# Dilated attention on eight cores: units of 256 queries summed in PSUM, widest dilation first, denominators inverted by Ln and Exp, a third of the masks on GpSimd

**Profiler page.** The page is one execution under the profiler, slowest core; times in us unless marked ns, Lnnn a source line. Parts: engine busy times, 40 slices in busy tenths (PEclk is TensorE's granted clock), DMA queues, the critical chain, the costliest instruction groups (busy, mean ns, idle before and its releaser), DMA issues. The chain is left out here.

```text
span 4664.8 us, 66508 instructions; the slowest of 8 cores (4610.9 to 4664.8 us)
## 1 busy us (share of the span) xinstructions
PE 3874.9 (83%) x18480; PEld 1757.7 (38%) x18480; DVE 2891.7 (62%) x4925; ACT 1996.0 (43%) x3834; POOL 280.1 (6%) x382
## 2 busy tenths in 40 slices
PE   5877645556779939999957878989999799999999
PEld 2333322222334414444423434444444344444444
DVE  2333488889566626666725555655656497777774
ACT  3444423333333314333315556555565454444442
POOL 1000100000000000000001111111111000000000
PEclk9998878778889969999979999999999899999999
DMA  6475441221665675655465464444221455555544
GB/s 138 105 118 135 108 152 50 74 73 36 195 155 193 170 140 195 194 184 165 154 196 155 121 166 136 132 133 106 78 89 61 143 164 188 186 185 185 185 167 151
DMA packets 295632, 660.47 MB, mean 142 GB/s; under 512 B 26992, under 2 KB 113648, under 8 KB 290416
## 3 DMA queue, kind: packets, MB, share of 16 engines
q1 hardware_dynamic: 287392, 592.26, 39.3%
q0 software_dynamic: 7888, 63.97, 9.0%
HBM read 606.84 MB, written 154.14 MB: 163 GB/s over the span
## 5 line engine op out<-in xcount | busy, mean ns | idle before, releaser
L809 DVE SCALAR_TENSOR_TENSOR sb<-ps,sb,sb 128x511 f32<-128x511 f32 (+1 forms) x1408 | 1028.7, 744 | 630.1 <-ACT sb L755 610.7
L719 PE MATMUL ps<-sb,sb 128*128 128x512 bf16 x5632 | 1266.9, 381 | 127.5 <-DMA sb<-ffn_up_b 116.5
L1045 PE MATMUL ps<-sb,sb 128*128 128x512 bf16 x4160 | 981.0, 385 | 96.5 <-ACT sb L1219 50.6
L753 ACT ACTIVATE sb<-ps,sb 128x512 f32<-128x512 f32 x704 | 478.9, 683 | 982.9 <-PE ps L719 982.1
L719 PEld LDWEIGHTS ps<-sb,sb 128*128 128x128 bf16 x5632 | 551.4, 98 | 809.7 <-issue 160.6
L693 PE MATMUL ps<-sb,sb 128*128 128x512 bf16 x3328 | 751.0, 381 | 72.1 <-DMA sb<-l_wo_b 59.0
L1045 PEld LDWEIGHTS ps<-sb,sb 128*128 128x128 bf16 x4160 | 403.0, 99 | 564.7 <-issue 137.8
L693 PEld LDWEIGHTS ps<-sb,sb 128*128 128x128 bf16 x3328 | 326.3, 98 | 470.9 <-issue 83.6
L203 PE MATMUL ps<-sb,sb 128*128 128x512 bf16 x1600 | 376.5, 391 | 67.0 <-ACT sb L248 53.0
L523 ACT ACTIVATE sb<-ps 128x512 bf16<-128x512 f32 (+1 forms) x384 | 210.6, 551 | 383.0 <-PE ps L490 381.5
L542 DVE TENSOR_TENSOR sb<-sb,ps 128x512 f32<-128x512 f32 (+1 forms) x384 | 324.2, 844 | 9.9 <-PE ps L506 7.9
(11 more groups left out here) (102 smaller groups left out, 3266.0 us busy)
## 6 DMA issues: line engine op xcount, KB each, us to landing
sb<-ffn_up_b SPq DMA_DIRECT2D x352, 512.0 KB, 5.3
sb<-ffn_dn_b SPq DMA_DIRECT2D x128, 704.0 KB, 5.0
sb<-x2T SPq DMA_DIRECT2D x192, 256.0 KB, 4.3
sb<-xT SPq DMA_DIRECT2D x128, 256.0 KB, 7.1
x3T<-sb SPq DMA_DIRECT2D x128, 256.0 KB, 2.3
sb<-x3T SPq DMA_DIRECT2D x128, 256.0 KB, 4.8
ffn_up_b<-ffn_up_f POOLq DMA_DIRECT2D x10, 2048.0 KB, 17.8
sb<-v0p SPq DMA_DIRECT2D x32, 512.0 KB, 8.7
```

The costliest lines, as they stand in the source:

```text
L719: i = e.matmul(cx.ps[U % 5][:], self.wu[m % 4][:, kc, half * 128:(half + 1) * 128], self.xn[ti % 2][:, kc, :], start=kc == 0, stop=kc == 7)
L753: e.activation(out=self.y[m % 3][:, half, :], in_=cx.ps[U % 5][:], func=AF.Identity, scale=cw[:, self.l, j + 22 * half, 2:3])
L809: e.scalar_tensor_tensor(out=y, in0=cx.ps[U % 5][:, 0:NT - s], scalar=cw[:, l, j + 22 * half, k:k + 1], in1=y, op0=ALU.mult, op1=ALU.add). ...
L1045: m = e.matmul(cx.ps[i % 4][:], lhs(kc), rhs(kc), start=kc == 0, stop=kc == K - 1)
```

**Starting point.**

| | before |
|---|---|
| time, 3 runs | 4666.39, 4787.44, 4836.85 us (median 4787.44) |
| profiled execution | 4666.64 us |
| its span, slowest core | 4664.8 us (cores 4610.9 to 4664.8) |
| mean granted TensorE clock | 0.931 to 0.936 of full speed |
| TensorE busy | 3874.9 us (83%) |
| VectorE busy | 2891.7 us (62%) |
| ScalarE busy | 1996.0 us (43%) |
| GpSimd busy | 280.1 us (6%) |
| attention, first score to first matmul of MLP 0 | 535.9 to 1192.2 us |

**Reference program.**

```python
DILATED = ((128, 1), (512, 4), (2048, 16))

def banded_causal_attention(q, k, v, reach):   # queries m attend keys m-reach..m, in blocks of 128
    ...
    s = jnp.einsum('...nqd,...nkd->...nqk', qb, kb) * (hd ** -0.5)
    mask = (rel >= 0) & (rel <= reach) & (kpos >= 0)
    s = jnp.where(mask, s, -jnp.inf)
    m = jnp.max(s, axis=-1, keepdims=True)
    p = jnp.exp(s - m)
    den = jnp.sum(p, axis=-1, keepdims=True)
    o = jnp.einsum('...nqk,...nkd->...nqd', p, vb) / den
    lse = (m + jnp.log(den))[..., 0]
...
def dilated_attention(q, k, v):
    for window, dil in DILATED:
        split = lambda t: t.reshape(Bn, H, S // dil, dil, hd).swapaxes(2, 3)
        o, lse = banded_causal_attention(split(q), split(k), split(v), window // dil)
        ...
    wts = jax.nn.softmax(jnp.stack(lses), axis=0)
    return jnp.sum(wts[..., None] * jnp.stack(outs), axis=0)
```

**Patch.** In the attention, two neighbouring blocks of 128 queries form a unit. Its PSUM bank collects every block of keys that reaches these 256 queries (up to three), for values and denominators, so that there is one addition of 512 elements for a unit (192 in all) instead of one for a block (384). The dilations go 16, 4, 1; units of dilation 16 are copied to the accumulator, which is no longer zeroed. q, k and the accumulator have two buffers, the ring of probabilities has 10, v has one buffer for each dilation and comes in larger transfers. During dilation 1 a tile of 512 is finished as soon as its two units are added: ScalarE takes Ln and Exp(-x) of the denominators, VectorE multiplies. Every third mask is multiplied by GpSimd. The scaling of retention's output weights moves to GpSimd in MLP 0, one slab of 128 output rows for each tile. In the retention the output projection's groups are issued ahead of the gate's, so that the gate's bank is not the one that the next step's first value group takes, and cos and sin are loaded three steps earlier.

```diff
--- before.py
+++ after.py
@@ -445,176 +445,212 @@
+    LAG = 4
+    RING = 10
     def __init__(self, cx):
         A = cx.sb
         A.reset()
...
+        self.q = A.ring(2, [128, 2, S], BF16)
+        self.k = A.ring(2, [128, S], BF16)
+        self.acc = A.ring(2, [128, 2, S], F32)
+        self.v = A.ring(3, [128, 32, 2, 128], BF16)
+        self.p = A.ring(self.RING, [128, 2, 256], BF16)
+        self.o = A.ring(3, [128, NT], BF16)
         self.rc = A.ring(2, [128, NT], F32)
...
+        self.blocks = [(d, r, kb, 32 // d) for d in (16, 4, 1) for r in range(d) for kb in range(32 // d)]
+    def keys(self, n):
+        d, r, kb, nk = self.blocks[n % 96]
         k0 = r + d * 128 * kb
...
+        return slice(k0, k0 + d * 127 + 1, d)
+    def queries(self, n):
+        d, r, kb, nk = self.blocks[n % 96]
+        nq = 256 if kb + 1 < nk else 128
+        k0 = r + d * 128 * kb
+        return slice(k0, k0 + d * (nq - 1) + 1, d), nq
+    def done_with(self, n):
+        _, _, kb, nk = self.blocks[n % 96]
+        return (n + 1) // 2 if n % 2 and kb + 1 < nk else n // 2
+    def pool_masks(self, n):
+        return (n + 1) // 3
     def pe(self, e, cx):
+        def scores(n):
+            c = n // 96
+            qs, nq = self.queries(n)
+            if n % 96 == 0:
+                e.wait_ge(cx.q_in.sem(c), cx.q_in.at(c))
+                e.wait_ge(cx.k_in.sem(c), cx.k_in.at(c))
+                e.wait_ge(cx.pool_q.sem, cx.pool_q.at(4))
+            e.wait_ge(cx.act_p.sem, cx.act_p.at(n - 3))
+            e.matmul(cx.ps[n % 4][:, 0:2 * nq].rearrange("p (a n) -> p a n", a=2), self.k[c % 2][:, self.keys(n)],
+                     self.q[c % 2][:, :, qs], start=True, stop=True).then_inc(cx.pe_s.sem, 1)
+        def unit(u):
+            c, b = divmod(2 * u, 96)
+            pi = b // 32
+            out, v, m = cx.ps[4 + u % 4], self.v[pi], 2 * u
+            _, _, kb, _ = self.blocks[b]
+            if b % 32 == 0:
+                e.wait_ge(cx.v_in[pi].sem, cx.v_in[pi].at((2, 4, 4)[pi] * (c + 1)))
+            e.wait_ge(cx.dve_acc.sem, cx.dve_acc.at(u - 3))
+            e.wait_ge(cx.dve_m.sem, cx.dve_m.at(m + 2 - self.pool_masks(m + 1)))
+            e.wait_ge(cx.pool_m.sem, cx.pool_m.at(self.pool_masks(m + 1)))
+            parts = [(m, 0, 256, 0)] + ([(m - 1, 128, 256, 0)] if kb else []) + [(m + 1, 0, 128, 128)]
+            for den in range(2):
+                for k, (n, lo, hi, at) in enumerate(parts):
+                    for hh in range(2):
+                        w = cx.onespad[:, hh, :] if den else v[:, n % 32, hh, :]
+                        i = e.matmul(out[:, 256 * den + at:256 * den + at + hi - lo], w, self.p[n % self.RING][:, hh, lo:hi],
+                                     start=k == 0 and hh == 0, stop=k == len(parts) - 1 and hh == 1)
+            i.then_inc(cx.pe_o.sem, 1)
+        for n in range(384):
+            scores(n)
+            if n % 2 and n > self.LAG:
+                unit((n - self.LAG) // 2)
+        for u in range((383 - self.LAG) // 2 + 1, 192):
+            unit(u)
+    def final(self, n, lag):
+        u, odd = divmod(n - self.LAG - lag, 2)
+        c, k = divmod(u, 48)
+        if odd or u < 0 or k < 32 or k % 2 == 0:
+            return None
+        return 8 * c + (k - 33) // 2
+    def act(self, e, cx):
+        def exp(n):
+            _, nq = self.queries(n)
+            e.wait_ge(cx.pe_s.sem, cx.pe_s.at(n + 1))
+            if n >= self.RING:
+                e.wait_ge(cx.pe_o.sem, cx.pe_o.at(self.done_with(n - self.RING) + 1))
+            e.activation(out=self.p[n % self.RING][:, :, 0:nq], in_=cx.ps[n % 4][:, 0:2 * nq].rearrange("p (a n) -> p a n", a=2),
+                         func=AF.Exp, scale=0.125).then_inc(cx.act_p.sem, 1)
+        def reciprocal(f):
+            c, t = divmod(f, 8)
+            rc = self.rc[f % 2]
+            e.wait_ge(cx.dve_acc.sem, cx.dve_acc.at(48 * c + 34 + 2 * t))
+            e.wait_ge(cx.dve_at.sem, cx.dve_at.at(f - 1))
+            e.activation(out=rc[:], in_=self.acc[c % 2][:, 1, tsl(t)], func=AF.Ln).then_inc(cx.act_dl.sem, 1)
+            e.wait_ge(cx.act_dl.sem, cx.act_dl.at(f + 1))
+            e.activation(out=rc[:], in_=rc[:], func=AF.Exp, scale=-1.0).then_inc(cx.act_dr.sem, 1)
+        for n in range(384 + self.LAG + 8):
+            if n < 384:
+                exp(n)
+            f = self.final(n, 4)
+            if f is not None:
+                reciprocal(f)
+    def dve(self, e, cx):
+        def mask(n):
+            _, nq = self.queries(n)
+            p = self.p[n % self.RING][:, :, 0:nq]
+            e.wait_ge(cx.act_p.sem, cx.act_p.at(n + 1))
+            e.tensor_tensor(out=p, in0=p, in1=cx.amask2[:, :, 0:nq], op=ALU.mult).then_inc(cx.dve_m.sem, 1)
+        def add(u):
+            c, b = divmod(2 * u, 96)
+            qs, _ = self.queries(2 * u)
+            acc, ps = self.acc[c % 2][:, :, qs], cx.ps[4 + u % 4][:].rearrange("p (a n) -> p a n", a=2)
+            e.wait_ge(cx.pe_o.sem, cx.pe_o.at(u + 1))
+            if b < 32:
+                e.wait_ge(cx.dve_at.sem, cx.dve_at.at(8 * (c - 1)))
+                e.tensor_copy(out=acc, in_=ps).then_inc(cx.dve_acc.sem, 1)
+            else:
+                e.wait_ge(cx.dve_acc.sem, cx.dve_acc.at(48 * c + 16 * (b // 32)))
+                e.tensor_tensor(out=acc, in0=acc, in1=ps, op=ALU.add).then_inc(cx.dve_acc.sem, 1)
+        def divide(f):
+            c, t = divmod(f, 8)
+            e.wait_ge(cx.act_dr.sem, cx.act_dr.at(f + 1))
+            if f >= 3:
+                e.wait_ge(cx.a_out.sem(f - 3), cx.a_out.at(f - 3))
+            e.tensor_tensor(out=self.o[f % 3][:], in0=self.acc[c % 2][:, 0, tsl(t)], in1=self.rc[f % 2][:],
+                            op=ALU.mult).then_inc(cx.dve_at.sem, 1)
+        for n in range(384 + self.LAG + 12):
+            f = self.final(n, 8)
+            if f is not None:
+                divide(f)
+            if n < 384 and n % 3 != 2:
+                mask(n)
+            u, odd = divmod(n - self.LAG - 2, 2)
+            if odd and 0 <= u < 192:
+                add(u)
+    def pool(self, e, cx):
+        for q in self.q:
+            e.memset(q[64:128, 0, :], 0.0).then_inc(cx.pool_q.sem, 1)
+            e.memset(q[0:64, 1, :], 0.0).then_inc(cx.pool_q.sem, 1)
+        for n in range(2, 384, 3):
+            _, nq = self.queries(n)
+            p = self.p[n % self.RING][:, :, 0:nq]
+            e.wait_ge(cx.act_p.sem, cx.act_p.at(n + 1))
+            e.tensor_tensor(out=p, in0=p, in1=cx.amask2[:, :, 0:nq], op=ALU.mult).then_inc(cx.pool_m.sem, 1)
+    def sp(self, e, cx):
+        def load_qk(c):
+            if c >= 4:
+                return
+            e.wait_ge(cx.pe_s.sem, cx.pe_s.at(96 * (c - 1)))
+            e.dma_start(out=self.k[c % 2][:], in_=cx.d.kT0[c * 128:(c + 1) * 128, :]).then_inc(cx.k_in.sem(c), 16)
+            for hh in range(2):
+                r0 = c * 128 + 64 * hh
+                e.dma_start(out=self.q[c % 2][64 * hh:64 * hh + 64, hh, :], in_=cx.d.qT0[r0:r0 + 64, :]).then_inc(cx.q_in.sem(c), 16)
+        def load_v(c, pi):
+            if c >= 4:
+                return
+            d = (16, 4, 1)[pi]
+            e.wait_ge(cx.pe_o.sem, cx.pe_o.at(48 * (c - 1) + 16 * (pi + 1)))
+            cols = slice(c * 256, (c + 1) * 256)
+            if d == 16:
+                dst = self.v[pi][:].rearrange("p (r k) h e -> p r k (h e)", r=16)
+                for kb in range(2):
+                    src = cx.d.v0p[2048 * kb:2048 * kb + 2048, cols].rearrange("(j r) e -> j r e", r=16)
+                    e.dma_start(out=dst[:, :, kb, :], in_=src).then_inc(cx.v_in[pi].sem, 16)
+            else:
+                dst = self.v[pi][:].rearrange("p k h e -> p k (h e)")
+                for r in range(4):
+                    src = cx.d.v0p[r:S:4, cols] if d == 4 else cx.d.v0p[1024 * r:1024 * r + 1024, cols]
+                    e.dma_start(out=dst[:, 8 * r:8 * r + 8, :],
+                                in_=src.rearrange("(k j) e -> j k e", j=128)).then_inc(cx.v_in[pi].sem, 16)
+        load_qk(0)
+        for pi in range(3):
+            load_v(0, pi)
         for c in range(4):
...
+            load_qk(c + 1)
+            load_v(c + 1, 0)
+            load_v(c + 1, 1)
+            for t in range(NTILES):
+                f = 8 * c + t
+                e.wait_ge(cx.dve_at.sem, cx.dve_at.at(f + 1))
+                e.dma_start(out=cx.d.abT[c * 128:(c + 1) * 128, tsl(t)], in_=self.o[f % 3][:]).then_inc(cx.a_out.sem(f), 16)
+            load_v(c + 1, 2)
+        for f in range(29, 32):
+            e.wait_ge(cx.a_out.sem(f), cx.a_out.at(f))
     def close(self, cx):
...
+        for s, k in ((cx.pe_s, 384), (cx.pe_o, 192), (cx.act_p, 384), (cx.act_dl, 32), (cx.act_dr, 32),
+                     (cx.dve_m, 256), (cx.pool_m, 128), (cx.dve_acc, 192), (cx.dve_at, 32), (cx.pool_q, 4), (cx.q_in, 4),
+                     (cx.k_in, 4), (cx.v_in[0], 8), (cx.v_in[1], 16), (cx.v_in[2], 16), (cx.a_out, 32)):
             s.close(k)
```

(61 more changed lines are left out.)

26 lines of the change are left out of this document (removed).

**Estimate beforehand.** VectorE was taken to bound the attention, 629 of 656 us. From the profiled 4665 us, 200 for attention and 35 for retention gave 4430, stated as 4445 us for upward scatter, range 4340 to 4590 us.

**Effect.** Run time went down by 6.2%.

| | before | after |
|---|---|---|
| time, median of 4 runs | 4732.71 us | 4387.03 us |
| profiled execution | 4666.64 us | 4366.19 us |
| TensorE busy | 3874.9 us | 3841.2 us |
| VectorE busy | 2891.7 us | 2645.5 us |
| ScalarE busy | 1996.0 us | 2008.3 us |

The change made the kernel faster: ratio 0.9375, 95% interval 0.9305 to 0.9445. TensorE and ScalarE do about what they did, VectorE 246 us less and GpSimd 185 us more. TensorE's idle time in the profiled executions fell from 790 to 523 us. Some executions of either kernel run with one half of the chip at a lower clock and take longer; they are in the medians and not in the ratio.

What follows compares the result with a forecast made beforehand.

Steps and rivals of the forecast that it cites:

- The other two terms: Attention, units of dilations 4 and 1: 1.8 us each, set by TensorE and VectorE in dilation 4, by ScalarE in dilation 1.
- The step for dilation 1: Attention, dilation 1: ScalarE's Exp, Ln and Exp set the pace at 1.8 us per unit.
- the price of a mask: Attention, VectorE: 256 masks left there at 393 ns each, 101 us.
- The other side: Attention: GpSimd masks of 6 us hold units back, 768 us of attention, time 4775 us; slower by over 2% 0.02.

**Why the prediction was right, and where its steps missed.**

The forecast was a gain of 235 us (200 in the attention, 35 in the retention, 0 to 5 us lost in MLP 0) and, with 15 us added because the runs of before scattered upward, a time of 4445 us, 4340 to 4590. Measured were 4387.03 us and 295 us of span in the mean of the cores: 262.9 less in the attention, 59.0 less in the retention, 26.5 more in MLP 0. Attention and retention gave 87 us more than forecast and MLP 0 took 26.5 back, so the number is nearer than its terms.

**The main cause.** VectorE set the pace of the attention before, as the prediction said. It put VectorE's work at 629 of 656 us; the groups do add up to 629.5, but their instructions overlap at the ends, and VectorE was busy in 563.9 of the 656.3 us. While it added, masked and inverted, TensorE stood still: 87.6, 42.5 and 43.0 us at the three changes of chunk, 59.0 behind the last one and 6.9 for the first v, 239 us in all (waits over 3 us, slowest core). After the change 23.6 are left, all of them ahead of MLP 0. That is 215 of the 263 us; the other 48 are that TensorE got through its blocks in 369 us instead of 417. The two belong together: VectorE's work at the ends of the chunks could move into the blocks because additions of 179.0 us instead of 324.2 leave it room there. With one addition for each block of keys put back alone, a chunk took 118 us instead of 91.

**What each step is worth.** Put back alone in the kernel after, one addition for each block of keys made the attention 105.8 us longer, VectorE's reciprocal 72.3 us and a single buffer of q and k 46.5 us. So the summing of up to three key blocks in PSUM is the largest of the three. They are prices in the new kernel and not shares of the 262.9 us: the first two hold what TensorE lost by a lower granted clock (one dilation 16 took 41.6 us at 0.63 and 44.2 us at 0.71, against 33.2 us at 1.00), and the wait for k was not what ended the standing in the kernel before (9.8 us for k, then 33 us for VectorE's masks). The weight scaling made the first change of chunk 45 us longer than the other two (87.6 us against 42.5 and 43.0) and has left the stage. That part, the second accumulator, the order of dilations and the larger transfers of v were not run alone.

**The pace that is left.** The prediction priced a unit, the sum for 256 queries, at 2.1, 1.8 and 1.8 us in dilations 16, 4 and 1, 91 us for the 48 units of a chunk. The trace shows 91 us. Dilation 16 came as forecast, full on TensorE, because a score with queries 16 apart takes 1.08 us: 33.2 us against 33.6. The other two terms were mis-sized and cancelled by luck: dilation 4 took 26.4 us instead of 28.8, dilation 1 took 31.4. The step for dilation 1 also named the wrong engine: ScalarE (Exp, Ln, Exp) was to set its pace and was busy in 22.21 of 31.40 us, VectorE in 25.57, TensorE in 24.56. ScalarE waited 28.9 us over the attention for the additions ahead of its Ln; what sets the pace of dilation 1 was not tested.

**The mis-sized terms in the attention.** On top of 91 us it put 9 a chunk for waits between engines, 15 for the first v and 35 to MLP 0, 450 us in all. Measured from the first score to MLP 0 were 393 us: the four chunks took 363.7 us, 91 each with all waits in them, the first value matmul started 4.6 us behind the first score, and from the last value matmul to MLP 0 it was 24 us. From 656 us that is a gain of 263 instead of 200.

**VectorE's work.** The 192 additions, 256 masks and 32 final products were put at 175, 101 and 22 us, 298 in all, and took 179.0, 140.6 and 28.6, 348.2 in all. The step that failed is the price of a mask, 393 ns taken from a kernel in which GpSimd had no masks; beside GpSimd's it was 566. It cost nothing that shows, since VectorE still had room (busy in 316.6 of 393 us). With all masks on VectorE each took 393 ns again and the attention 418.7 us against 421.2, no clear difference: the third of the masks on GpSimd is no part of the gain. A GpSimd mask holds VectorE's off: one that takes 0.42 us alone started under it, took 1.34 and ended 0.28 us behind GpSimd's. The Trainium skill, page "SBUF — State Buffer", section "SBUF: two separate sides", says that the port pair shared by the two engines is "an exclusive lock, not a bandwidth split", held for a whole instruction. The trace agrees: VectorE's masks that started under GpSimd's end 0.28 us behind them in the median, and its copies out of PSUM took 1.03 us beside GpSimd's masks and 1.04 without. The price depends on how often the two meet: with one addition for each block of keys put back and the same third of the masks on GpSimd, 9 long masks instead of 67 started under one of GpSimd's, and a mask took 409 ns.

**The retention.** The size was low (35 against 59.0 us) and the cause was wrong. The step was that TensorE waits 47 us for the gate's bank and that the new order of gate and output projection gives back most of it. With the old order put back alone the retention was 8.2 us longer, 1244.4 us, while five other runs with the new order lay between 1231.8 and 1245.1: waits of at most 1.7 us at 45 places were replaced by others. The other 51 us or more are left to the earlier load of cos and sin, the only other edit of that stage: VectorE had waited 85.0 us in 8 waits for sin with its update of the state queued behind, and the state matmuls waited 64.1 us for that, up to 11.2 at once; after, nothing waited for sin, and with the old order put back and the early load kept the waits for the state were 8.7 us in the mean of the cores, against 67.9 before. The early load was not undone alone; its share is what the order does not explain.

**MLP 0.** What GpSimd's scaling of the weights costs there was put at 0 to 5 us; the stage lost 26.5. The step looked at whether GpSimd's other work is late, and not at what the transfers of the weight scaling do to the weights that TensorE waits for: 12.6 MB more over MLP 0 (8 slabs of 1024 KB read and 512 KB written). Without the scaling there, with a plain conversion during the attention instead, MLP 0 was 1189.4 us, as before (1190.2). TensorE's wait for the weights of the up projection went from 90.1 us in the mean of the cores to 107.7, and back to 89.6 without the scaling. Whether the reads, their place behind the other conversions or GpSimd's arithmetic do it was not separated.

**The other side.** Slower would have needed GpSimd masks of about 6 us; they took 1.1.

**What to carry to other kernels.**

Where VectorE adds partial sums out of PSUM, let TensorE sum all that belongs to an output before it is read: the matmul columns stay the same and the additions halve. Price an operation that is moved to GpSimd together with what it does to VectorE's operations of two SBUF inputs beside it; here the move was worth nothing. Look for a single long DMA wait on an engine that is not the bottleneck, and move background transfers into the stage whose DMA share is low (0.3 to 0.5 in most of the attention after the change, 0.6 to 0.85 around the conversions in MLP 0), instead of the one that waits for its weights. Moving the scaling out of the attention, where it had held up VectorE for 45 us, still paid; a plain conversion in the attention, without the scaling, cost nothing there (417.6 us). Before a long wait is counted as a gain, look at what ends next behind it: in the kernel before, k came some 33 us ahead of VectorE's masks.
